# The mLSTM gates of a hybrid encoder layer, computed with tokens on the partitions and kept on the chip, instead of with gates on the partitions and stored to HBM

### What does this kernel compute?

```python
def mlstm_branch(ml_q, ml_k, ml_v, ml_o, ml_g, conv_w, conv_b, gate_b, norm_g):
    ...
    gates = (ml_g.astype(jnp.float32).reshape(B, S, 4, ML_HEADS)
             + gate_b.astype(jnp.float32)).transpose(2, 0, 3, 1)
    i_fw, f_fw, i_bw, f_bw = gates[0], gates[1], gates[2], gates[3]
    h_fw = mlstm_chunkwise(q, k, v, i_fw, jax.nn.log_sigmoid(f_fw))
    flip = lambda t: jnp.flip(t, axis=2)
    h_bw = flip(mlstm_chunkwise(flip(q), flip(k), flip(v), flip(i_bw), flip(jax.nn.log_sigmoid(f_bw))))
    ...

def reference(x, w_in, ...):
    ...
    proj = x @ w_in[l]
    da_q, da_k, da_v, ml_q, ml_k, ml_v, ml_o, ml_g, br_g = jnp.split(proj, split_at, axis=-1)
    ...
    y_attn = diff_attention(qa, ka, va, da_lambda[l], da_subln_g[l], lambda_init)
    y_mlstm = mlstm_branch(ml_q, ml_k, ml_v, ml_o, ml_g, ml_conv_w[l], ml_conv_b[l],
                           ml_gate_b[l], ml_norm_g[l])
    gates = jax.nn.sigmoid(br_g.reshape(B, S, N_BRANCH, D))
    merged = gates[:, :, 0] * (y_attn @ w_branch_attn[l]) + gates[:, :, 1] * (y_mlstm @ w_branch_mlstm[l])
    x = layer_norm(DN_ALPHA * x + (merged @ w_out[l]).astype(x.dtype), ln1_g[l], ln1_b[l])
    y_peer = peer(x, peer_w_q[l], peer_sub_keys[l], peer_u[l], peer_v[l])
    x = layer_norm(DN_ALPHA * x + y_peer.astype(x.dtype), ln2_g[l], ln2_b[l])
```

### What does the change do?

The gates become one unit. For each of the eight token tiles the tokens are now the weights (128x128) and the 16 gate columns are streamed, so that the result lies with tokens on the partitions, 128x(8x16), in one bank. The bias is broadcast to all partitions. The log-sigmoid runs on [128, 64], its last step at the end of VectorE's list for the stage, in place. The gates stay in SBUF until the mLSTM stage, where TensorE transposes them in 32 pieces of 128x4 into four rows of [4, 1024] over three PSUM tiles, and VectorE copies each row to SBUF before its scans. The stores to HBM, the loads and the wait for them go away, and the ring of output buffers has three instead of four.

```diff
@@ -1028,22 +1028,23 @@
-    GATES = 4 * ML_HEADS
...
-    OUT = 4
+    OUT = 3
     out = [st.sb(f"out{r}", [P, WIDTH]) for r in range(OUT)]
-    gate_b = st.sb("gate_b", [GATES, 1])
+    gate_b = st.sb("gate_b", [P, 16])
...
+    log_tmp = st.sb("log_tmp", [P, 3, TILES, 2, ML_HEADS])
+    forget = ml["gates"][:, :, :].rearrange("p t (d k h) -> p t d k h", d=2, k=2)[:, :, :, 1, :]
...
-    units += [("gates", half, "dve") for half in range(2)]
+    units.append(("gates", None, "dve"))
...
-            sp.dma_start(gate_b[:, :], dram["gate_b"]).then_inc(small_in, 16)
+            sp.dma_start(gate_b[:, :], dram["gate_b"].partition_broadcast(P)).then_inc(small_in, 16)
...
-                if b == 3:
-                    for half in range(2):
-                        sp.wait_ge(logged, half + 1)
-                        for name, row in (("gates", out[2 * half]), ("log_gates", out[2 * half + 1])):
-                            sp.dma_start(spilled[name][:, halves(half)], row[0:GATES, :]).then_inc(gates_stored, 16)
...
-            sp.wait_ge(gates_stored, 64)
...
                 if kind == "gates":
-                    for k in range(KT):
-                        last = three_passes(nc, bank[0:GATES, :], gates_high[:, k, :], gates_low[:, k, :],
-                                            x_high[:, k, halves(which)], x_low[:, k, halves(which)], k == 0, k == KT - 1)
+                    for t in range(TILES):
+                        for k in range(KT):
+                            rows = slice(t * P, (t + 1) * P)
+                            last = three_passes(nc, bank[:, t * 16:(t + 1) * 16], x_high[:, k, rows], x_low[:, k, rows],
+                                                gates_high[:, k, :], gates_low[:, k, :], k == 0, k == KT - 1)
...
                 if kind == "gates":
-                    act.wait_ge(absf_done, which + 1)
-                    log = out[2 * which + 1][0:GATES, :]
-                    nc.scalar.activation(log, log, ACT.Exp).then_inc(exp_done, 1)
-                    act.wait_ge(exp_done, which + 1)
-                    nc.scalar.activation(log, log, ACT.Ln, bias=1.0).then_inc(ln_done, 1)
+                    act.wait_ge(absf_done, 1)
+                    nc.scalar.activation(log_tmp[:, 1, :, :, :], log_tmp[:, 0, :, :, :], ACT.Exp).then_inc(exp_done, 1)
+                    act.wait_ge(exp_done, 1)
+                    nc.scalar.activation(log_tmp[:, 2, :, :, :], log_tmp[:, 1, :, :, :], ACT.Ln, bias=1.0).then_inc(ln_done, 1)
...
-                    if n == 0:
-                        act.wait_ge(gates_stored, 64)
...
                 if kind == "gates":
-                    gate, log = out[2 * which][0:GATES, :], out[2 * which + 1][0:GATES, :]
-                    v.tensor_scalar(gate, bank[0:GATES, :], gate_b[:, 0:1], None, ALU.add).then_inc(dve_copied, 1)
+                    v.tensor_tensor(ml["gates"][:, :, :], bank[:, 0:TILES * 16].rearrange("p (t g) -> p t g", g=16),
+                                    gate_b[:, :].unsqueeze(1).to_broadcast([P, TILES, 16]), ALU.add).then_inc(dve_copied, 1)
                     dve.wait_ge(dve_copied, emptied(i))

-                    chain.step(v.tensor_scalar(log, gate, -1.0, None, ALU.mult))
-                    v.tensor_tensor(log, log, gate, ALU.min).then_inc(absf_done, 1)
-                    dve.wait_ge(ln_done, which + 1)
-                    v.scalar_tensor_tensor(log, gate, 0.0, log, ALU.min, ALU.subtract).then_inc(logged, 1)
+                    chain.step(v.tensor_scalar(log_tmp[:, 0, :, :, :], forget, -1.0, None, ALU.mult))
+                    v.tensor_tensor(log_tmp[:, 0, :, :, :], log_tmp[:, 0, :, :, :], forget, ALU.min).then_inc(absf_done, 1)
...
+            dve.wait_ge(ln_done, 1)
+            chain.step(v.scalar_tensor_tensor(forget, forget, 0.0, log_tmp[:, 2, :, :, :], ALU.min, ALU.subtract))
...
-    return {"q_t": st.sb("q_t", [P, ML_HEADS, SEQ]), "k_t": st.sb("k_t", [P, ML_HEADS, SEQ])}
+    return {"q_t": st.sb("q_t", [P, ML_HEADS, SEQ]), "k_t": st.sb("k_t", [P, ML_HEADS, SEQ]),
+            "gates": st.sb("gates", [P, TILES, 16])}
...
+        row_ps = [rows.ps(f"row{r}", [ML_HEADS, SEQ]) for r in range(3)]
...
-                for d in range(2):
-                    at = 2 * d * ML_HEADS
-                    sp.dma_start(f_row[d][:, :], spilled["log_gates"][at + ML_HEADS:at + 2 * ML_HEADS, :]).then_inc(rows_in[d], 16)
-                    sp.dma_start(i_row[d][:, :], spilled["gates"][at:at + ML_HEADS, :]).then_inc(rows_in[d], 16)
...
+                for g in range(4):
+                    if g == 3:
+                        pe.wait_ge(copied, 1)
+                    for t in range(TILES):
+                        last = nc.tensor.transpose(row_ps[g % 3][:, t * P:(t + 1) * P],
+                                                   ml["gates"][:, t, g * ML_HEADS:(g + 1) * ML_HEADS], ident[:, :])
+                    last.then_inc(turned, 1)
...
+                for g in range(4):
+                    dve.wait_ge(turned, g + 1)
+                    dst = (i_row if g % 2 == 0 else f_row)[g // 2]
+                    v.tensor_copy(dst[:, :], row_ps[g % 3][:, :]).then_inc(copied, 1)
+                dve.wait_ge(copied, 4)
...
-                    dve.wait_ge(rows_in[d], 32)
```

More of the change, by code:

```diff
@@ L1061, in project_stage @@
     rotated = st.sem("rotated")
-    exp_done, ln_done, absf_done, logged = st.sem("exp_done"), st.sem("ln_done"), st.sem("absf_done"), st.sem("logged")
-    gates_stored = st.sem("gates_stored")
+    exp_done, ln_done, absf_done = st.sem("exp_done"), st.sem("ln_done"), st.sem("absf_done")
     silu_done = st.sem("silu_done")
@@ L1606, in shared_values, with mlstm_stage @@
     return {"v": Stage(nc, ctx, "da_values").sb("v", [P, TILES, WIDTH])}
-def mlstm_stage(nc, st, consts, ml, y_t, dram, spilled):
+def mlstm_stage(nc, st, consts, ml, y_t, dram):
     ident, mask, pick = consts["ident"], consts["mask"], consts["pick"]
@@ L1627, in mlstm_stage @@
         zeros = rows.sb("zeros", [ML_HEADS, SEQ])
+        row_ps = [rows.ps(f"row{r}", [ML_HEADS, SEQ]) for r in range(3)]
         cols_ps = rows.ps("cols", [P, 2, 2, TILES, ML_HEADS])
         g_in, zeroed = rows.sem("g_in"), rows.sem("zeroed")
-        rows_in = [rows.sem(f"rows_in{d}") for d in range(2)]
-        ready, back, u_copied, chain_sem = (rows.sem(n) for n in ("ready", "back", "u_copied", "chain"))
+        turned, copied, ready, back, u_copied, chain_sem = (rows.sem(n) for n in ("turned", "copied", "ready", "back", "u_copied", "chain"))
         with nc.Block() as block:
@@ L2108, in layer_program @@
             with ExitStack() as stage_ctx:
-                mlstm_stage(nc, Stage(nc, stage_ctx, "mlstm"), consts, ml, mix_t, dram, spilled)
+                mlstm_stage(nc, Stage(nc, stage_ctx, "mlstm"), consts, ml, mix_t, dram)
         with ExitStack() as stage_ctx:
@@ L2148 @@
         "w_in": a["w_in"][0],
-        "gate_b": a["ml_gate_b"].reshape(4 * ML_HEADS, 1),
+        "gate_b": a["ml_gate_b"].reshape(4 * ML_HEADS),
         "conv_w": a["ml_conv_w"][0].T.reshape(2 * ML_HEADS, P, CONV).transpose(1, 0, 2),
@@ L2180 @@
     spilled = {name: nc.dram_tensor(f"spilled_{name}", (SEQ, WIDTH), F32, kind="Internal").ap() for name in ("v", "ml_v", "ml_o")}
-    spilled.update({name: nc.dram_tensor(f"spilled_{name}", (4 * ML_HEADS, SEQ), F32, kind="Internal").ap() for name in ("gates", "log_gates")})
     layer_program(nc, dram, spilled, x1_rows, gates_dram, out_rows)
```

### What did one profiled run look like?

The page is one execution under the profiler, slowest core; times in us unless marked ns, Lnnn a source line. Parts: engine busy times, 40 slices in busy tenths (PEclk is TensorE's granted clock), DMA queues, the critical chain, the costliest instruction groups (busy, mean ns, idle before and its releaser), DMA issues. The chain is left out here.

```text
span 3679.0 us, 37836 instructions
## 1 busy us (share of the span) xinstructions
PE 3285.2 (89%) x12485; PEld 2053.7 (56%) x12485; DVE 2531.3 (69%) x5332; ACT 817.9 (22%) x1825; POOL 1550.4 (42%) x1296
## 2 busy tenths in 40 slices
PE   8999978869988489899999676899999999999995
PEld 6776655546666355555555465455555555555552
DVE  6421965531134698799977698688888888888777
ACT  2221853321111122222222576000000000000000
POOL 0000000000000388778777344466666566656664
PEclk9999988879999699999999677999999999999997
DMA  3122100031211899999999679999999999999995
GB/s 119 48 75 82 30 2 1 1 97 35 64 68 63 284 341 343 348 347 350 351 345 339 218 277 322 370 399 386 394 393 397 396 391 397 392 398 388 403 399 211
DMA packets 390563, 943.99 MB, mean 257 GB/s; under 512 B 30900, under 2 KB 173492, under 8 KB 390408
## 3 DMA queue, kind: packets, MB, share of 16 engines
q0 software_dynamic: 184320, 671.17, 48.0%
q1 hardware_dynamic: 206088, 270.93, 21.2%
HBM read 899.65 MB, written 42.34 MB: 256 GB/s over the span
## 5 line engine op out<-in xcount | busy, mean ns | idle before, releaser
L725 PE MATMUL experts_h_ps<-mix_mix_t,experts_g_build 128*128 128x384 f32 x2048 | 683.5, 487 | 20.8 <-DMA experts_g_build<-gates_by_expert 20.8
L733 PE MATMUL experts_y_ps<-experts_g_build,experts_weighed_e 128*128 128x512 f32 x1536 | 680.2, 592 | 1.0 <-DVE experts_weighed_e L870 1.0
L243 POOL DMA_INDIRECT route_u_rows<-in_u,route_expert x256 | 307.3, 1200 | 788.4 <-DVE route_expert L134 686.0
L662 POOL DMA_INDIRECT experts_u_rows<-in_u,experts_expert_now x384 | 466.6, 1215 | 356.9 <-DVE experts_dots L876 237.5
L662 POOL DMA_INDIRECT experts_v_rows<-in_v,experts_expert_now x384 | 451.2, 1175 | 324.0 <-DVE experts_acc L885 218.6
L725 PEld LDWEIGHTS experts_h_ps<-mix_mix_t,experts_g_build 128*128 128x128 f32 x2048 | 390.1, 191 | 320.7 <-issue 62.1
L876 DVE CUSTOM_DVE_ANT_0 experts_u_rows<-experts_u_rows,experts_x_mid 128x1024 f32<-128x1024 f32 x384 | 461.0, 1222 | 145.0 <-DMA experts_u_rows<-in_u,experts_expert_now 143.1
L885 DVE SCALAR_TENSOR_TENSOR experts_acc<-experts_v_rows,experts_weight,experts_acc 128x1024 f32<-128x1024 f32 x384 | 492.8, 1283 | 86.9 <-DMA experts_v_rows<-in_v,experts_expert_now 64.5
L298 PE MATMUL route_y_ps<-route_v_rows,route_diag 128*128 128x512 f32 x1024 | 460.3, 601 | 31.7 <-DMA route_v_rows<-in_v,route_expert 25.8
L733 PEld LDWEIGHTS experts_y_ps<-experts_g_build,experts_weighed_e 128*128 128x128 f32 x1536 | 291.8, 190 | 341.7 <-issue 306.1
L243 POOL DMA_INDIRECT route_v_rows<-in_v,route_expert x256 | 308.8, 1206 | 84.3 <-issue 63.7
(11 more groups left out here) (302 smaller groups left out, 4105.2 us busy)
## 6 DMA issues: line engine op xcount, KB each, us to landing
experts_g_build<-in_u_t SPq DMA_DIRECT2D x128, 512.0 KB, 7.2
experts_g_build<-in_v SPq DMA_DIRECT2D x128, 512.0 KB, 9.7
gates_by_expert<-experts_g_build SPq DMA_DIRECT2D x6, 4096.0 KB, 33.2
experts_g_build<-gates_by_expert SPq DMA_DIRECT2D x64, 384.0 KB, 8.0
proj_w_raw<-in_w_in SPq DMA_DIRECT2D x6, 2048.0 KB, 7.9
merge_w_raw<-in_w_in SPq DMA_DIRECT2D x16, 512.0 KB
route_w_q<-in_w_q SPq DMA_DIRECT2D x8, 1024.0 KB, 13.0
experts_u_rows<-in_u,experts_expert_now POOLq DMA_INDIRECT x384, 7.9
```

What stands on the lines that cost most here:

```text
L243: nc.gpsimd.indirect_dma_start(rows[:, :], None, table, bass.IndirectOffsetOnAxis(ap=routes["expert"][:, t, at:at + 1], axis=0)).then_inc( ...
L662: nc.gpsimd.indirect_dma_start(rows[q % RING][:, :], None, table, bass.IndirectOffsetOnAxis(ap=expert_now[m][:, s:s + 1], axis=0)).then_in ...
L725: last = nc.tensor.matmul(h_ps[e % 2][:, 0:N_DENSE], u_e(e, k), x1t[:, k, DENSE_START:SEQ], start=(k == 0), stop=(k == KT - 1))
L733: last = nc.tensor.matmul(y_ps[t][c][:, :], weighed_e[e % 2][:, t * P:(t + 1) * P], v_e(e, c), start=False, stop=final)
```

### How fast was the old version?

| | |
|---|---|
| median of 3 runs | 3674.4 us (3672.96 to 3680.79) |
| the profiled execution | 3680.79 us, span 3679.0 us, mean granted TensorE clock 0.940 |
| busy over the span | TensorE 89%, VectorE 69%, GpSimd 42%, ScalarE 22% |
| 104 to 127 us (gates, and units on either side) | TensorE busy 23.00 of 23.00 us, granted clock 1.00; VectorE 15.12 us; ScalarE 9.87 us |
| 539 to 585 us (start of mLSTM) | TensorE busy 27.90 of 46.00 us, granted clock 0.63; VectorE 27.03 us |
| VectorE, one subtraction over 4x1024 numbers in the mLSTM stage | 1.21 us |

### What did the forecast say?

The prediction took TensorE to set the pace in the projection and in the first part of the mLSTM stage, where a single chain runs. Its terms, 11 + 5.5 = 16.5 us added, gave 3691 us, range 3681 to 3702.

### Did it help?

Change in run time: +0.79%.

The changed kernel takes 3704.22 us (median of 4 runs, 3700.64 to 3705.27), the kernel before 3673.68 us (median of 4, 3670.3 to 3680.79). The ratio is 1.0079, with a 95% interval from 1.0066 to 1.009: slower by 24 to 33 us, by the ratio 29 us. The record holds 30 runs of the changed kernel in all, from 3697.73 to 3711.19 us with a median of 3702.3 us; the ratio goes by the four runs of each kernel named first.

What follows compares the result with a forecast made beforehand.

Steps and rivals of the forecast that it cites:

- TensorE's queue sets the end of the projection: Projection: TensorE is busy throughout the stretch around the gates, so every microsecond added to its queue moves the end.
- A pass goes at the pace of its load, about 0.115 us: Projection gates: matmuls loading 128 columns and streaming 16 go at the pace of the loads, about 0.115 us each.
- All 192 passes go at that pace: Projection gates: 192 matmuls at about 0.115 us take 22 us against about 11.0 us before, so 11 us are added.
- term of 11 us: Projection: the gates' share of the forecast loss, 11 us out of 16.5 us.
- upper bound for the loads: Projection gates: 192 loads at 0.188 us each, at most 36 us.
- VectorE, ScalarE, the stores and the smaller ring don't count: Projection: VectorE and ScalarE are not the limit, and four stores leave the sync queue; no time was put on these.
- The scan of the mLSTM stage starts 5 to 6 us later: mLSTM start: transposes and last copy replace a 3.2 us wait; scan starts 8 to 9.5 us in, 5 to 6 later.
- Nothing downstream absorbs it: After the projection and mLSTM start: the summed 16.5 us reach the end, with nothing downstream to absorb them.
- the 5.5 us for the mLSTM stage: mLSTM stage: the later scan's share of the forecast loss, 5.5 us out of 16.5 us.
- The alternative that loads overlap down to 0.06 us a pass: Gates stay 11.5 us, transposes at twice the pace: only 3 us added, 3677 us, no change; chance of same 0.13.

### Why was the prediction wrong: the pace of the loads held only while the clock was full?

The main cause of the measured 29 us: the gates became one run of 192 matmuls that load 128 columns each and stream only 16, and during this run, although it keeps TensorE busy without a gap, the chip lowered TensorE's granted clock from 2.4 GHz (1.00) to 1.2 GHz (0.50). One matmul with its weight load is called a pass here. The loss in the projection is 27.8 us by the start of attention. With the same 192 matmuls dealt out three at a time among wide ones, which stream 512 columns, the clock stayed at 1.00 and the loss there was 10.2 us. So 10.2 us are the price of the loads, and 17.6 us that of the half clock. With the gate columns as weights again, and all else of the change kept, the kernel took 1.0009 times as long as the kernel before (interval 0.9999 to 1.0019), so the rest costs at most about 7 us.

Step by step:

- *TensorE's queue sets the end of the projection, so what is added to it moves the end.* Right. TensorE was busy in 23.00 of 23.00 us before and after, and the 27.8 us of the projection were still there at the routing stage, which began 28.7 us later.
- *A pass goes at the pace of its load, about 0.115 us.* Right while the clock was full: passes started every 0.112 us for the first 4.2 us. Luck had a part in it. The pace was taken from transposes at the start of the mLSTM stage of the kernel before, which load 128 columns from 4 partitions and start 0.107 us apart, and the windows around them (columns: length, TensorE busy and count, granted clock, DMA share, GB/s) show the half clock:

```profile
540.00:550.00 10.00, 0.64 (x6) 0.50 0.03 6
550.00:560.00 10.00, 3.09 (x28) 0.50 0.00 0
```

  At that clock a gate pass took 0.214 us, twice as long as those transposes. So their pace was not that of the gate passes at the same clock, and it came near the 0.112 us only because the gates began at full clock; what makes the two kinds differ, no run shows. The Trainium skill, in "TensorE: Matmul & The Clock Gate", section "LDWEIGHTS (loading the stationary operand)", gives the load time as the number of columns divided by 1.2, in ns, an estimate of 107 ns for 128 columns. The transposes at half clock were 107 ns apart and the gate passes at full clock 112 ns, near this estimate; the gate passes at half clock were 214 ns apart, and there the measurement decides.
- *All 192 passes go at that pace: 22 us, 11 more than before.* This is the step that failed. The prediction took one pace for the whole run and put no cost on a change of the clock. The clock fell to 0.50 when the run was about 4.2 us old and stayed there; the remaining passes, about 153, started every 0.214 us, the run took 37 us, and the wide matmuls behind it ran at half pace for another 4.8 us. The prediction's term of 11 us was 27.8 us. Its upper bound for the loads, 36 us at 0.188 us each, came out 1 us under the 37 us measured, and by luck: at full clock a load lasted about 0.19 us while passes started every 0.112 us, so the loads overlapped and their duration was not the pace.
- *VectorE, ScalarE, the stores and the smaller ring don't count.* Right: with the gate columns as weights again and the rest of the change kept, three output buffers included, attention began 0.5 us later than in the kernel before (355.1 against 354.6 us).
- *The scan of the mLSTM stage starts 5 to 6 us later.* Right in kind, too large: it started 3.7 us later. The 32 transposes were put at 7 to 8.6 us; the upper figure is that of four at the end of attention, 0.27 us each at a clock of 0.50, and no row stands behind the 7. With 1.2 us for the copy this makes 8.2 to 9.8 us, not the 8 to 9.5 us that the sum used. In fact the clock was 0.50 over the first 2.2 us of the transposes and 0.88 over the next 3 us, all 32 took 5.06 us, and VectorE's copies of 1.2 us, back to back, set the start.
- *Nothing downstream absorbs it.* Right for the loss of the projection up to the routing stage (28.7 us). Not borne out for the later scan: in the profiled pair the kernel after was 28.8 us behind at the start of the mLSTM stage and 28.6 us at its end, so nothing of the 3.7 us was left. Over the same pair the routing stage hides 8.5 us, but that stage varied by 16 us between six traces in which it was the same.

The term of the projection was 16.8 us too small, and of the 5.5 us for the mLSTM stage the profiled pair kept nothing. Together that is 11 us too little; with 1 us that attention lost, it is near the 13 us by which the forecast of 3691 us lies under the 3704 us measured, just outside the range that ended at 3702. The alternative that loads overlap down to 0.06 us a pass was refuted by the first 4 us of the run, at 0.112 us a pass.

That the clock fell with the run of narrow matmuls, and not with the load of a weight block from HBM that was under way, is shown by the same run at a place without such a load (0 to 1 GB/s): there too the clock fell, 3.4 us after the run began, and the run took as long, 37.7 us. The Trainium skill, in "TensorE: Matmul & The Clock Gate", section "Part 1: The HAM clock gate (the "warmup" mystery)", says that "the default state is throttled, and activity releases the throttle". The traces agree as far as the clock rose again under wide matmuls, 4.8 us after the run ended; but it had fallen to 0.50 in windows in which TensorE was busy for 2.00 of 2.00 us.

What stays open: what about the run of narrow matmuls lowers the clock, since few streamed columns and many weight loads came together wherever it fell in the projection; and how much of the 3.7 us in the mLSTM stage reaches the end. The part of that stage behind the scans, from its first broadcast matmul to the request of the merge weights, varied between 192.5 us (the kernel after) and 196.7 us (the kernel before) over the six traces, and the total of the kernel with only the rest of the change has an interval of -0.4 to 7 us.

### What carries over to other kernels?

When a change swaps the roles of weights and streamed operand in a thin matmul, count the loads first, and then ask what the engine's clock will be during the run: a busy TensorE need not be one at full clock. A pace read in one stretch can be carried over to another only with the granted clock of both beside it, and for the same kind of matmul. What paid here was to keep the thin operand as weights and stream the long one, with a cheap transpose behind it for the other layout (with eight transposes of 16x128 attention began 0.5 us later than before). Dealing the narrow matmuls out among wide ones kept the clock, but not for nothing: attention began 10.2 us later.

### What did the runs show of the hardware that was not expected?

- The granted clock fell to 0.50 with TensorE busy in every window, without an idle gap, and stayed there for the rest of the run of 192 narrow matmuls (about 33 us).
- With the narrow matmuls in eight runs of 24, 2.7 us long, each between units of 24 wide ones, the clock fell too, though not behind the first run: from 120 to 190 us the windows of 5 us show 0.74 to 0.92, and from 122.7 to 126.0 us it was 0.51, with wide matmuls already running. The projection ended 10.8 us later than with the same matmuls dealt out three at a time.
- The pace of the gate passes followed the clock: 0.112 us a pass at 1.00, 0.214 at 0.50. Transposes that load 128 columns from 4 partitions were 0.107 us apart at 0.50, half the time of a gate pass at that clock.
